# Scan chain of a hybrid decoder layer moved by one slot among the weight groups

## What was changed

The state product moves from slot 4 to slot 5 and the products and turns of the two chunks from slots 5 to 8 to slots 6 to 9; the turn of the normed rows goes from slot 12 to 13. ScalarE runs the first chunk's exponents in slot 1 and copies the token rows in slot 2, ahead of the second chunk's exponents; VectorE follows with its inputs in slot 2 and the decay matrices in slots 3 and 4. The state has a buffer of its own, which also holds the scaled inputs of the state product; YT now lies in XDT. Gate and squares of the first chunk are separate from those of the second. In the last scan group (g = 7) state, products and turn keep their slots, but the inputs, the copied rows and the decay matrices move as in the others.

```diff
-        XDS = Y[:, 1, :]
...
-        YT = sb("YT", [P, NC], c=post)
+        ST = sb("ST", [P, NC], c=post)
+        YT = XDT[:, 0, :]
...
-        ST = flat_th[:, NC:2 * NC]
+        XDS = ST
...
# TensorE
-                hooks = {0: [lambda: scan_cb(g)], 4: [lambda: scan_state(g)]}
+                hooks = {0: [lambda: scan_cb(g)], 5 - (g == 7): [lambda: scan_state(g)]}
...
-                    hooks.update({5: [lambda: channel_y0(g)], 6: [lambda: turn_y0(g)], 7: [lambda: channel_y1(g)],
-                                  8: [lambda: turn_y1(g)], 12: [lambda: scan_turn_y(g)]})
+                    hooks.update({6: [lambda: channel_y0(g)], 7: [lambda: turn_y0(g)], 8: [lambda: channel_y1(g)],
+                                  9: [lambda: turn_y1(g)], 13: [lambda: scan_turn_y(g)]})
...
# ScalarE
+            def first_squares(g):
+                act.wait_ge(s_yh, g + 1)
+                act.activation(ZT[:, 0, :], Y[:, 0, :], ACT.Square, accum_out=SS[:, 0:1]).then_inc(s_ss, 1)
+
             def scan_squares(g):
                 act.wait_ge(s_yg, g + 1)
-                for t in range(2):
-                    act.activation(ZT[:, t, :], Y[:, t, :], ACT.Square, accum_out=SS[:, t:t + 1]).then_inc(s_ss, 1)
+                act.activation(ZT[:, 1, :], Y[:, 1, :], ACT.Square, accum_out=SS[:, 1:2]).then_inc(s_ss, 1)
...
-                hooks = {1: [lambda: token_rows(g), lambda: scan_exp(g, 0)], 2: [lambda: scan_exp(g, 1)], 4: [lambda: scan_state(g)]}
+                hooks = {1: [lambda: scan_exp(g, 0)], 2: [lambda: token_rows(g), lambda: scan_exp(g, 1)], 5 - (g == 7): [lambda: scan_state(g)]}
                 if g == 7:
-                    hooks.update({7: [lambda: scan_squares(g)], 8: [lambda: scan_norm(g)], 10: [lambda: scan_split(g, k0)]})
+                    hooks.update({6: [lambda: first_squares(g)], 7: [lambda: scan_squares(g)], 8: [lambda: scan_norm(g)], 10: [lambda: scan_split(g, k0)]})
                 else:
-                    hooks.update({5: [lambda: copy_channels(2 * g + 1)], 7: [lambda: copy_channels(2 * g + 2)], 9: [lambda: scan_squares(g)],
-                                  10: [lambda: scan_norm(g)], 12: [lambda: scan_split(g, k0)]})
+                    hooks.update({6: [lambda: copy_channels(2 * g + 1)], 8: [lambda: copy_channels(2 * g + 2)], 9: [lambda: first_squares(g)],
+                                  10: [lambda: scan_squares(g)], 11: [lambda: scan_norm(g)], 13: [lambda: scan_split(g, k0)]})
...
-                hk[8] = [lambda: conv(e, m)]
+                hk[8] = hk.get(8, []) + [lambda: conv(e, m)]
...
# VectorE
                 dve.tensor_tensor(Y[:, 0, :], X7[:, :], XD[:, 0, :], ALU.add).then_inc(s_y0d, 1)
+                dve.drain()
+                dve.scalar_tensor_tensor(Y[:, 0, :], Y[:, 0, :], 0.5, ZT[:, 0, :], ALU.mult, ALU.mult).then_inc(s_yh, 1)
...
-                YO = XDT[:, 0, :]
+                YO = XDT[:, 1, :]
...
-                dve.scalar_tensor_tensor(Y[:, :, :], Y[:, :, :], 0.5, ZT[:, :, :], ALU.mult, ALU.mult).then_inc(s_yg, 1)
+                dve.scalar_tensor_tensor(Y[:, 1, :], Y[:, 1, :], 0.5, ZT[:, 1, :], ALU.mult, ALU.mult).then_inc(s_yg, 1)
...
-                a, b, c = (5, 6, 10) if g == 7 else (6, 8, 13)
-                return {0: [lambda: scan_first(g)], 1: [lambda: scan_inputs(g)],
-                        2: [lambda: scan_w(g, 0)], 3: [lambda: scan_w(g, 1)], a: [lambda: scan_y0(g)], b: [lambda: scan_y1(g)],
+                a, b, c = (5, 6, 10) if g == 7 else (7, 9, 14)
+                return {0: [lambda: scan_first(g)], 2: [lambda: scan_inputs(g)],
+                        3: [lambda: scan_w(g, 0)], 4: [lambda: scan_w(g, 1)], a: [lambda: scan_y0(g)], b: [lambda: scan_y1(g)],
...
-                hk[9] = [lambda: taps(m, 1)] + hk.get(9, [])
+                hk[9] = hk.get(9, []) + [lambda: taps(m, 1)]
```

More of the change, by code:

```diff
@@ L226, in build @@
         s_zt = sem("z_tanh_ready")
+        s_yh = sem("first_chunk_gated")
         s_yg = sem("gated_y_ready")
@@ L1300, in copy_channels @@
                 act.wait_ge(s_yc, n)
-                act.activation(YT[:, :], X7[:, :], ACT.Copy).then_inc(s_yt, 1)
+                act.activation(YT, X7[:, :], ACT.Copy).then_inc(s_yt, 1)
             def scan_iteration(C, par, e, m, g=None, k0=None):
```

## The program it belongs to

```python
def ssd_chunked(xdt, a, bm, cm):
    ...
    cb = jnp.einsum('bclgn,bcsgn->bgcls', cm, bm)
    y_diag = jnp.einsum('bgcls,bgrcls,bcsgrp->bclgrp', cb, decay, x)
    decay_states = jnp.exp(a_cs[..., -1:] - a_cs)
    states = jnp.einsum('bclgn,bgrcl,bclgrp->bcgrpn', bm, decay_states, x).astype(jnp.float32)
    ...
    y_off = jnp.einsum('bclgn,bcgrpn,bgrcl->bclgrp', cm, prev, jnp.exp(a_cs))
    return (y_diag + y_off).reshape(Bsz, S, H, P).astype(xdt.dtype)

def mamba2_mixer(z, xbc, dt_raw, conv_w, conv_b, dt_bias, a_log, ssm_d, ssm_norm_w):
    ...
    y = ssd_chunked(xs * dt[..., None].astype(xs.dtype), dt * a, bm, cm)
    y = y + ssm_d[:, None] * xs
    y = y.reshape(Bsz, S, SSM_D_INNER) * jax.nn.silu(z)
    yg = y.reshape(Bsz, S, SSM_GROUPS, SSM_D_INNER // SSM_GROUPS).astype(jnp.float32)
    yg = yg * lax.rsqrt(jnp.mean(yg * yg, axis=-1, keepdims=True) + EPS)
    return (yg.reshape(Bsz, S, SSM_D_INNER) * ssm_norm_w.astype(jnp.float32)).astype(z.dtype)
```

## The kernel as it stood

| | before |
|---|---|
| median of 3 runs, us | 2047.46 |
| profiled execution, us | 2047.67 |
| its span, us | 2045.9 |
| PE busy | 2025.9 us, 99% |
| PEld busy (weight loads) | 1668.7 us, 82% |
| DVE busy | 1356.8 us, 66% |
| ACT busy | 1032.9 us, 50% |
| POOL busy | 217.8 us, 11% |
| granted TensorE clock | 0.998 |
| chain that ended last | PE 90%, DVE 3%, ACT 3%, issue 2% |

### Its profile

One profiled execution on the slowest core, in us unless ns is written; L12 is line 12 of the kernel. 1 busy time (PEld: TensorE's weight loads), 2 busy tenths in 40 slices (PEclk: granted clock), 3 DMA queues, 4 the chain that ended last, 5 costly groups with the idle time before them and its releaser, 6 DMA issues.

```text
span 2045.9 us, 26506 instructions
## 1 busy us (share of the span) xinstructions
PE 2025.9 (99%) x9426; PEld 1668.7 (82%) x9426; DVE 1356.8 (66%) x1629; ACT 1032.9 (50%) x1448; POOL 217.8 (11%) x374
## 2 busy tenths in 40 slices
PE   9999999999999999999999999999999999999997
PEld 7888888888888878778878888888888888888886
DVE  6755767676665677785678877666557556655664
ACT  5444646454543476674567744554334434434443
POOL 4000111111010012210021111001001000000000
PEclk9999999999999999999999999999999999999999
DMA  8756666666557666666666677766666666666663
GB/s 274 218 167 193 195 186 190 189 189 186 173 181 232 187 193 192 190 193 210 180 177 196 196 246 238 227 208 212 216 194 201 224 194 191 230 200 183 224 215 135
DMA packets 202341, 410.43 MB, mean 201 GB/s; under 512 B 15136, under 2 KB 15232, under 8 KB 200816
## 3 DMA queue, kind: packets, MB, share of 16 engines
q1 hardware_dynamic: 188656, 364.56, 57.9%
q0 software_dynamic: 13392, 43.91, 7.5%
q10 hardware_dynamic: 176, 0.40, 0.1%
HBM read 379.91 MB, written 2.16 MB: 187 GB/s over the span
## 4 chain that ended last, share of the span: by engine, by line
PE 90%; DVE 3%; ACT 3%; issue 2%; ACTq 1%; DVEq 1%; POOLq 0%; POOL 0%; DMA 0%
PE acc L303 28%; PE acc L305 28%; PE acc L304 28%; DVE lo L270 1%; ACT hi L264 1%; ACT W L1267 1%; PE x L896 1%; PE x L964 1%; PE tr L913 1%; PE tr L338 1%; ACTq L1268 0%; PE x L903 0%; PE x L828 0%; DVE XCT L1618 0%; PE tr L915 0%
## 5 line engine op out<-in xcount | busy, mean ns | idle before, releaser
L270 DVE TENSOR_TENSOR lo<-raw,hi 128x1024 fp32r<-128x1024 f32 x688 | 835.0, 1228 | 489.9 <-ACT hi L264 483.5
L264 ACT ACTIVATE hi<-raw 128x1024 fp32r<-128x1024 f32 x688 | 719.7, 1057 | 627.2 <-PE acc L305 577.2
L303 PE MATMUL acc<-hi,LAh 128*128 128x512 f32 x1840 | 730.5, 397 | 2.1 <-DVE lo L270 2.1
L305 PE MATMUL acc<-hi,LAl 128*128 128x512 f32 x1840 | 717.2, 390 | 0.0
L304 PE MATMUL acc<-lo,LAh 128*128 128x512 f32 x1840 | 716.7, 390 | 0.0
L303 PEld LDWEIGHTS acc<-hi,LAh 128*128 128x128 f32 x1840 | 345.5, 188 | 80.9 <-DVE lo L270 5.9
L305 PEld LDWEIGHTS acc<-hi,LAl 128*128 128x128 f32 x1840 | 345.3, 188 | 72.8
L304 PEld LDWEIGHTS acc<-lo,LAh 128*128 128x128 f32 x1840 | 345.7, 188 | 70.5 <-issue 1.0
L303 PE MATMUL acc<-hi,LBh 128*128 128x512 f32 x896 | 349.8, 390 | 0.0
L305 PE MATMUL acc<-hi,LBl 128*128 128x512 f32 x896 | 348.7, 389 | 0.0
L304 PE MATMUL acc<-lo,LBh 128*128 128x512 f32 x896 | 348.6, 389 | 0.0
(11 more groups left out here) (319 smaller groups left out, 1251.2 us busy)
## 6 DMA issues: line engine op xcount, KB each, us to landing
raw<-w_in SPq DMA_DIRECT2D x304, 512.0 KB, 4.3
raw<-w_up SPq DMA_DIRECT2D x128, 512.0 KB, 3.9
raw<-w_down SPq DMA_DIRECT2D x128, 512.0 KB, 4.8
raw<-w_proj_ssm SPq DMA_DIRECT2D x64, 512.0 KB, 4.7
raw<-w_proj_nsa SPq DMA_DIRECT2D x32, 512.0 KB, 4.5
raw<-w_out SPq DMA_DIRECT2D x32, 512.0 KB, 5.6
W<-acs_rows POOLq DMA_DIRECT2D x8, 1024.0 KB, 6.7
W<-TB POOLq DMA_DIRECT2D x48, 128.0 KB, 4.2
```

The costliest lines, as they stand in the source:

```text
L264: act.activation(hi[:, sl, :, :], raw[:, sl, :, :], ACT.Copy).then_inc(s_hi, 1)
L270: dve.tensor_tensor(lo[:, sl, :, :], raw[:, sl, :, :], hi[:, sl, :, :].bitcast(F32), ALU.subtract).then_inc(s_lo, 1)
L303: pe.matmul(o, xh, wh, start=(k == 0), stop=False)
L305: x = pe.matmul(o, xl, wh, start=False, stop=(k == KT - 1))
```

## Measured

The edit hardly moved the run time (+0.16%).

The changed kernel takes 2050.28 us (median of 21 runs, 2050.03 to 2050.82), the kernel before 2046.94 us (median of 21 runs, 2043.77 to 2050.3). The ratio is 1.0016 with a 95% interval of 1.001 to 1.0022: 0.16% slower. The kernel before scatters over 6.5 us, the changed one over 0.8 us.

The account below looks back on a forecast made before the run. TensorE, busy for 99% of the span, was taken as the bound, with about 8 us as ceiling. Terms of -1.5, -0.5 and +1.0 made about -1 us: 2046.5 us, 8 in 10 between 2041.5 and 2050.5.

Parts of the forecast that it names:

- What bounds the stretch: Whole span: TensorE, busy for 99%, sets the end; only its idle time in the scan stretch can be won, about 8 us.
- The wait changes its name: Scan group 2: 1.27 us wait before the chunk products goes; a wait of about 1.05 us for group 6's low half comes.
- About 0.2 us is won per group, 1.5 us over seven: Scan groups: the new wait is shorter than the old by about 0.2 us each, 1.5 us over seven.
- The other moves keep their distances: Squares, norm and turn one slot later change nothing; VectorE's relieved full stretch gives perhaps 0.5 us of the end.
- The last group: Last scan group: decay matrices in VectorE's later slot end at 1176.22, TensorE wants them at 1175.23: 1.0 us lost.
- The way to the other side: VectorE full up to the turn, z about 1 us later in seven groups, exponents shifted: about 2053 us; slower: 0.14.

## Looking back

### Why the prediction was wrong

It said 2046.5 us, about 1 us faster or no change; the kernel became 3.3 us slower in the median. The time lay inside its range, the direction was wrong.

Some terms first. A scan group begins with TensorE's transpose of B, and its length is the distance to the next one. z is the input of the gate; VectorE copies the last part of it at the end of the scan iteration before, and ScalarE's exponents of a group can only start behind it. A quick group of two chunks has z at or ahead of the transpose and takes 51.1 us; a slow one has z 1.0 to 1.6 us behind it and takes 52.1 to 52.7 us. Group 6 of the weights is the one that the change puts ahead of the first chunk's products.

The main cause of the outcome: the change moves the second chunk's products, and with them its four VectorE operations, behind the point where VectorE, after 5.3 us without work, starts a stretch that is full up to z, so VectorE hands over z about 1 us behind the transpose in each of the six scan groups that follow right behind another one. ScalarE's exponents and the high half of group 6 start 1 us later than in a quick group, and TensorE waits about 1 us for it. With one of three convolution taps left out on VectorE in the changed kernel z came only 0.15 to 0.18 us behind the transpose and the time fell by 5.2 us, to 2045.07 us; with the second exponents moved behind that high half it fell by 4.3 us, to 2045.99 us, with z as late as ever. That the four operations make z late is read from VectorE's rows: it works without a gap for 20.85 us up to z, against 18.17 us in the kernel before with the norm one slot later, where these operations stand ahead of the stretch. No run moved them alone.

- **What bounds the stretch, right.** TensorE is busy for 99% of the span, and its few waits in the scan groups were the whole matter: the differences of eight group lengths add up to the difference of the spans.
- **The wait changes its name, right for a slow group.** The wait for the state's copy was to go and one for group 6's low half to come. The prediction put that low half at 829.71 us and the new wait at 1.05 us. The trace has it at 829.86 us. In the changed kernel a group with that wait takes 52.1 us, one without it 51.15 us: 0.97 us. That the time fits so well is in part luck: it was read from a group whose z was 1.24 us late, and after the change z is 0.99 us late for another reason.
- **"About 0.2 us is won per group, 1.5 us over seven", the step that failed.** The prediction took the waits of scan group 2, 1.27 us before and 1.05 us after, for all seven. That one was of the slow kind, 52.29 us, and there 0.19 us was indeed won. But the kernel before has quick groups of 51.11 us, where the wait is 0.35 us, and where z now comes late they became 52.1 us. In the profiled executions the seven groups lost 0.39 us together. The warning stood in the rows: the wait for the state was 5.4 us over six groups with 1.3 us the longest, so some groups had far less than the 1.27 us that was used for all.
- **"The other moves keep their distances", wrong.** Squares, norm and turn one slot later were to change nothing, and half a microsecond was to be won from VectorE's stretch. This is the second step that failed. VectorE indeed works 10.9 us less in all, but not where it counts: the second chunk's operations used to run in a stretch with idle times of 1.4 and 1.6 us around them, and their four, 2.8 us, now run where there is none. So z comes 0.99 us behind the transpose instead of 0.04 us ahead of it as in a quick group. With the norm alone moved one slot in the kernel before, z comes 0.26 to 0.31 us ahead of the transpose, the groups of two chunks that follow another scan group take 51.11 or 51.12 us, and the kernel takes 2043.85 us.
- **The last group, right in kind, half in size.** 1.0 us was forecast for the decay matrices, which come one slot later there; 2.09 us came. With only that group's order changed in the kernel before, it lost 1.07 us; the other 1.03 us is the late z, since with that order undone in the changed kernel the group stayed 1.03 us longer than before. This was the same omission once more: its start was read from a group with an early z and not moved.
- **The way to the other side** that the prediction named, VectorE full up to the turn and z 1 us later, is what happened. It was priced at about 2053 us, 1 us in each of seven groups. Only six groups follow right behind another one, and in the profiled execution of the kernel before three of these six were slow already, so it made 2050.3 us. What spoke for it was there to be counted: the second chunk's four operations and all that follows them up to z, about 21 us of work for VectorE in program order.
- **One small gain that nobody counted.** Scan group 0 went from 51.73 to 51.16 us. In it, and only there, ScalarE waited 1.5 us for a DMA that brings the token rows it copies; with the first exponents ahead of that copy it does not. Two other kernels with the old order of group 0 agree: with a wait of 1.20 us it took 51.45 us, with 1.26 us 51.51 us.

The medians hide one thing. The kernel before takes 2043.8 to 2050.3 us, and the explanation is that each of the six groups behind another may be of either kind, by how long three small GpSimd operations take (2.1 us or 3.4 to 3.8 us) ahead of ScalarE's norm, behind which the high halves of the weights queue. With the norm moved behind one of these high halves it takes 2043.43 to 2044.12 us. One execution of each kernel was profiled, so how often a group is slow is not known. The change of 3.3 us is the distance from a mixture to the slow kind in all groups; from the quick kind it is 6.4 us.

### What to carry to other kernels

Before a wait in one iteration is multiplied by the number of iterations, lay all iterations side by side, by the start of the same instruction in each: here two kinds of groups, 1.2 us or more apart, stood in one trace, and the number was read from the slow one. A kernel whose runs scatter by several microseconds may hold such a two-valued wait, as this one did, and its median then is a mixture that a change can turn into either end. Work that moves one slot later on an engine with idle time may land behind that idle time: count its queue from the last point where it waits to the hand-over that the others need.

### What the runs showed of the hardware

GpSimd and VectorE lengthen each other's operations when they meet. Before the change GpSimd's two multiplications of the skip term (line 740) ran beside a low half; GpSimd's and then VectorE's timeline, scan group 1, before:

```profile
771.50 3.02 POOL L740 TENSOR_TENSOR XTOK<-XTOK,DBC 128x512 f32<-128x512 f32 x2 [8.95 <-DVE Y L1728]
```

```profile
771.67 1.95 DVE L270 TENSOR_TENSOR lo<-raw,hi 128x1024 fp32r<-128x1024 f32 x1 [0.26 <-ACT hi L264]
```

The same pair after the change, where GpSimd is done before VectorE begins again:

```profile
774.31 2.04 POOL L741 TENSOR_TENSOR XTOK<-XTOK,DBC 128x512 f32<-128x512 f32 x2 [11.34 <-DVE ST L1734]
```

```profile
776.50 1.23 DVE L271 TENSOR_TENSOR lo<-raw,hi 128x1024 fp32r<-128x1024 f32 x1 [2.27 <-ACT hi L265]
```

The two multiplications take 2.04 us instead of 3.02, the subtraction 1.23 us instead of 1.95. It is most of why both engines are busy for less in the changed kernel: 6.9 of GpSimd's 11.9 us (line 740, 23.2 to 16.3 us) and, of VectorE's 10.9 us, 3.9 us in the low halves (835.0 to 831.1 us) and 5.9 us in the multiplications of the decay matrices (line 1681, 26.5 to 20.6 us), the first of which ran beside the same GpSimd work. The kernel as a whole became no shorter. The Trainium skill, "SBUF — State Buffer", section "SBUF: two separate sides", says that the two engines share a pair of SBUF ports under an exclusive lock, held for the whole instruction by an operation of GpSimd or, against a GpSimd operation that reads SBUF, by one of VectorE with two SBUF inputs. Both operations here are of that sort, and these rows, 0.98 us more on one engine and 0.72 us more on the other, agree with it. The small operations ahead of the norm, 0.22 or 0.85 us and 0.75 or 1.66 us for the same line, run beside VectorE's taps and low halves in quick and slow cases alike; whether the same lock is their reason was not tried.
